# Expert activation with Silu and one VectorE product less, with reordered last steps and moved transposes

### What does this kernel compute?

```python
gu = xb @ w_up[e] + b_up[e]
g = jnp.minimum(gu[:, :D_FF], SWIGLU_LIMIT)
up = jnp.clip(gu[:, D_FF:], -SWIGLU_LIMIT, SWIGLU_LIMIT)
act = (up + 1.0) * g * jax.nn.sigmoid(SWIGLU_ALPHA * g)
return act @ w_down[e] + b_down[e]
...
# times the token's gate, summed over its experts, added to x
ple_gate = jax.nn.sigmoid(rmsnorm(x, g_ple_gate) @ w_ple_gate)
x = x + ple_gate * rmsnorm(p @ w_ple_proj, g_ple_post)
```

### What was edited?

Silu, with the scale ALPHA, gives ALPHA * g * sigmoid(ALPHA * g) in one instruction; the factor 1/ALPHA goes into the gates that weight the experts' rows, after the copy of the gates that weights the down biases. The product of clamped `up + 1` and `g` is gone. At the end the third part's sum reads TensorE's bank in place of ScalarE's copy, the copy follows the third sigmoid, and VectorE's scalings, sums and adds of the last three parts are interleaved. The last expert's four transposes of `turn_ahead(3)` move from ahead of its down product to behind it.

```diff
 # ScalarE, expert
-act.activation(ACTS[:, 2, :], ACTS[:, 0, :], ACT.Sigmoid, scale=ALPHA).then_inc(m["sig_set"], 1)
+act.activation(ACTS[:, 2, :], ACTS[:, 0, :], ACT.Silu, scale=ALPHA).then_inc(m["sig_set"], 1)
...
-act.activation(TABLE, SSQ[:, 0:1], ACT.Sigmoid)
+act.activation(TABLE, SSQ[:, 0:1], ACT.Silu)
 # ScalarE, the end
 gated(1)
+gated(2)
 keep(3, 6, GX)
-for i in (2, 3, 4):
-    gated(i)
+gated(3)
+gated(4)
 # VectorE, activate
-dve.wait_ge(m["dve_step"], n * 2 + 1)
-dve.scalar_tensor_tensor(ACTS[:, 1, :], ACTS[:, 1, :], 1.0, ACTS[:, 0, :], ALU.add,
-                         ALU.mult).then_inc(m["dve_step"], 1)
-dve.wait_ge(m["dve_step"], n * 2 + 2)
+dve.wait_ge(m["dve_step"], n + 1)
 dve.wait_ge(m["sig_set"], n + 1)
-dve.tensor_tensor(ACTS[:, 1, :], ACTS[:, 1, :], ACTS[:, 2, :], ALU.mult).then_inc(m["act_set"], 1)
+dve.scalar_tensor_tensor(ACTS[:, 1, :], ACTS[:, 1, :], 1.0, ACTS[:, 2, :], ALU.add,
+                         ALU.mult).then_inc(m["act_set"], 1)
 # VectorE, after the copy of the gates
+dve.wait_ge(S["gates_ready"], 1)
+st.did(dve.tensor_scalar(GATES, GATES, 1.0 / ALPHA, None, ALU.mult))
+st.settle()
 # VectorE, the end: finish(i) is now scaled(i) and added(i)
+dve.wait_ge(S["gp_full"], 6)
+dve.tensor_tensor(GSIG[:, 1, 512:], bank[GX][:, :], KEPT[1], ALU.add).then_inc(S["pg_sum"], 1)
+scaled(2, *FIRST_PARTS[2])
 dve.wait_ge(S["gp_read"], 4)
-dve.tensor_tensor(GSIG[:, 1, 512:], KEPT[1], KEPT[3], ALU.add).then_inc(S["pg_sum"], 1)
-finish(2, *FIRST_PARTS[2])
-for h in range(2):
-    cols = slice(256 * h, 256 * (h + 1))
-    dve.wait_ge(S["gp_full"], 7 + h)
-    dve.tensor_tensor(GSIG[:, 1, cols], bank[(UG, UU)[h]][:, 0:256], KEPT[3][:, cols], ALU.add).then_inc(S["pg_sum"], 1)
-    finish(3 + h, *FIRST_PARTS[3 + h])
+last_sum(0)
+added(2, *FIRST_PARTS[2])
+scaled(3, *FIRST_PARTS[3])
+last_sum(1)
+added(3, *FIRST_PARTS[3])
+finish(4, *FIRST_PARTS[4])
 # TensorE, down: behind the two halves of the down product instead of ahead of them
+if isinstance(n, int) and n == E - 1:
+    turn_ahead(3)
```

More of the change, by code:

```diff
@@ L1332, in inverse_roots, with scaled, added, finish @@
                 dve.reciprocal(RSTD[:, 4:6], RSTD[:, 4:6]).then_inc(S["x3_ms"], 1)
-            def finish(i, t, cols):
+            def scaled(i, t, cols):
                 dve.wait_ge(S["pg_sig"], i + 1)
                 dve.tensor_tensor(GSIG[:, t, cols], GSIG[:, t, cols], PLEV[:, t, cols], ALU.mult).then_inc(S["gate_set"], 1)
+            def added(i, t, cols):
                 dve.wait_ge(S["gate_set"], i + 1)
                 dve.tensor_tensor(GSIG[:, t, cols], GSIG[:, t, cols], X2[:, t, cols], ALU.add).then_inc(S["fin_set"], 1)
+            def finish(i, t, cols):
+                scaled(i, t, cols)
+                added(i, t, cols)
+            def last_sum(h):
+                cols = slice(256 * h, 256 * (h + 1))
+                dve.wait_ge(S["gp_full"], 7 + h)
+                dve.tensor_tensor(GSIG[:, 1, cols], bank[(UG, UU)[h]][:, 0:256], KEPT[3][:, cols], ALU.add).then_inc(S["pg_sum"], 1)
             dve.wait_ge(S["xt3_late"], 2)
@@ L1811, in down @@
                 last.then_inc(m["wt_full"], 1)
-                if isinstance(n, int) and n == E - 1:
-                    turn_ahead(3)
                 pe.wait_ge(m["at_set"], n + 1)
```

### What did one profiled run look like?

The page is one execution under the profiler, slowest core; times in us unless marked ns, Lnnn a source line. Parts: engine busy times, 40 slices in busy tenths (PEclk is TensorE's granted clock), DMA queues, the critical chain, the costliest instruction groups (busy, mean ns, idle before and its releaser), DMA issues.

```text
span 1171.1 us, 15742 instructions
## 1 busy us (share of the span) xinstructions
PE 1107.6 (95%) x6530; PEld 495.6 (42%) x6530; DVE 404.4 (35%) x854; ACT 175.5 (15%) x272; POOL 157.7 (13%) x167
## 2 busy tenths in 40 slices
PE   8999999999999999999999999999999998998997
PEld 4588787533333333333333333333333333333343
DVE  6547859442222222322132232222222221222325
ACT  2262012320000000000211111111111110111113
POOL 2995655300000000000000000000000000000014
PEclk9999999999999999999999999999999999999999
DMA  9932437799999999999999999999999999999981
GB/s 305 346 129 72 144 147 294 313 414 428 428 428 431 429 434 433 427 436 434 424 436 430 426 435 432 429 434 432 426 439 433 423 436 430 429 434 428 426 375 38
DMA packets 40047, 441.04 MB, mean 377 GB/s; under 512 B 9748, under 2 KB 10064, under 8 KB 22352
## 3 DMA queue, kind: packets, MB, share of 16 engines
q1 hardware_dynamic: 38800, 436.91, 88.7%
q0 software_dynamic: 1104, 3.67, 0.9%
q10 hardware_dynamic: 112, 0.02, 0.0%
HBM read 439.54 MB, written 1.05 MB: 376 GB/s over the span
## 4 chain that ended last, share of the span: by engine, by line
PE 82%; DMA 9%; DVE 6%; ACT 2%; issue 1%; SPq 0%; DVEq 0%
PE bank L1769 34%; PE bank L1824 18%; DMA ring<-in_w_up_dram 9%; PE bank L1449 7%; PE bank L1839 5%; PE bank L1464 4%; PE bank L1645 2%; PE bank L1609 2%; PE bank L1617 2%; PE bank L1806 2%; PE bank L1944 2%; DVE arena L1244 2%; DVE arena L1248 2%; DVE arena L1242 2%; ACT arena L821 1%
## 5 line engine op out<-in xcount | busy, mean ns | idle before, releaser
L1769 PE MATMUL bank<-ring,arena 128*64 128x512 f32 x2048 | 449.3, 596 | 7.1 <-DMA ring<-in_w_up_dram 6.9
L1769 PEld LDWEIGHTS bank<-ring,arena 128*64 128x64 f32 x2048 | 144.2, 137 | 306.8 <-issue 295.5
L1824 PE MATMUL bank<-ring,arena 128*64 128x512 f32 x1024 | 226.8, 595 | 16.6 <-ACT arena L821 14.8
L1266 DVE TENSOR_TENSOR arena<-arena,bank 128x512 f32<-128x512 f32 x128 | 79.5, 682 | 284.7 <-PE bank L1839 284.7
L1240 DVE TENSOR_SCALAR arena<-bank 128x512 f32<-128x512 f32 x32 | 22.1, 691 | 336.6 <-PE bank L1769 336.6
L1824 PEld LDWEIGHTS bank<-ring,arena 128*64 128x64 f32 x1024 | 71.8, 137 | 151.0 <-issue 139.3
L631 POOL TENSOR_TENSOR ring<-ring 128x2048 f32<-128x2048 f32 x1 | 4.5, 4527 | 903.7 <-DMA ring<-in_w_ple_gate_dram 903.7
L819 ACT ACTIVATE arena<-arena 128x512 f32<-128x512 f32 x32 | 20.2, 631 | 479.1 <-DVE arena L1240 479.1
L1449 PE MATMUL bank<-arena,ring 128*128 128x256 f32 x384 | 86.4, 382 | 0.0
L1449 PEld LDWEIGHTS bank<-arena,ring 128*128 128x128 f32 x384 | 71.8, 190 | 12.7 <-issue 3.5
L1839 PE MATMUL bank<-arena 64*128 64x512 f32 x256 | 63.5, 614 | 0.0
(11 more groups left out here) (279 smaller groups left out, 815.5 us busy)
## 6 DMA issues: line engine op xcount, KB each, us to landing
ring<-in_w_up_dram SPq DMA_DIRECT2D x40, 4096.0 KB, 26.0
ring<-in_w_down_dram SPq DMA_DIRECT2D x24, 4096.0 KB, 28.0
ring<-in_w_up_dram SPq DMA_DIRECT2D x45, 2048.0 KB, 18.6
ring<-in_w_down_dram SPq DMA_DIRECT2D x15, 2048.0 KB, 13.8
ring<-in_w_in_dram SPq DMA_DIRECT2D x7, 2048.0 KB, 15.8
ring<-in_w_up_dram SPq DMA_DIRECT2D x6, 1024.0 KB, 32.3
ring<-in_w_glu_dram SPq DMA_DIRECT2D x2, 2048.0 KB, 8.5
ring<-in_w_out_dram SPq DMA_DIRECT2D x2, 2048.0 KB, 7.7
```

What stands on the lines that cost most here:

```text
L1266: dve.tensor_tensor(part, part, bank[at][:, :], ALU.add).then_inc(m["sc_add"], 1)
L1769: last = pe.matmul(bank[UG + w][HALF * h:HALF * (h + 1), :].rearrange("p (m j) -> p m j", j=4), XS[:, k, :], columns[:, h, :, :], start=Fa ...
L1824: last = pe.matmul(bank[YB][HALF * c:HALF * (c + 1), :], ACTT[:, j, HALF * h:HALF * (h + 1)], piece[:, j, 512 * c:512 * (c + 1)], start=(h ...
```

### How fast was the old version?

| | |
|---|---|
| median of 3 runs | 1171.62 us (1171.6 to 1173.53) |
| the profiled execution's own time | 1172.86 us |
| its span in the profile | 1171.1 us |
| TensorE busy | 1107.6 us, 95% |
| VectorE busy | 404.4 us, 35% |
| ScalarE busy | 175.5 us, 15% |
| moved by DMA | 441.04 MB, 377 GB/s over the span |

### Faster or slower?

About level: a run takes 0.28% less time than it did.

| | before | after |
|---|---|---|
| median | 1172.56 us (9 runs, 1171.6 to 1173.99) | 1169.29 us (9 runs, 1168.84 to 1170.08) |
| the profiled execution's own time, its span | 1172.86, 1171.1 us | 1168.84, 1167.1 us |
| TensorE, VectorE, ScalarE busy | 1107.6, 404.4, 175.5 us | 1117.6, 386.4, 175.3 us |
| first to last clamp of `g` (32 experts) | 245.7 to 1123.9 us | 245.4 to 1122.4 us |
| start of the gate product | 1140.22 us | 1137.98 us |

The ratio is 0.9972, with a 95% interval of 0.9964 to 0.9981: 3.3 us less. The profiled pair lies 4.0 us apart; of these 2.24 us are there when the gate product starts and 1.75 us come after it.

A forecast was written before the change was run, and what follows sets the result against it. The prediction took weight transfers to pace the expert stage; 2.2 us from the last three activations plus 1.7 us from the last steps made 3.9 us off 1171.6, so 1167.7, likeliest 1168.0 with a late down weight, range 1165.8 to 1170.3 us.

The forecast's parts named there:

- The transfers swallow the gain of the earlier experts: Expert stage, 29 of 32 experts: the 0.72 us cut from each chain only becomes a longer wait for weights.
- From 1062.31 on the chain holds three activations and no transfer: End of the expert stage, after the last wait for weights: three activations shorter by 0.72 us each gain 2.2 us.
- a reserve of 0.3 us: Last three experts: a down weight landing late may take part of their gain, so 1168.0 us instead of 1167.7.
- The term of 2.2 us for the expert stage: Expert stage: 3 x 0.72 us gained by the three activations from 1062.31 us on.
- The last steps, 1.7 us: After TensorE's sixth product: replayed durations in the new order end the last add at about 1166.5 instead of 1168.2 us.
- The moved transposes: Last expert's transposes: hidden under one ScalarE copy before and another after the change, costing under 0.1 us.
- Silu's price: Each expert's activation: Silu runs beside VectorE's clamp, as Sigmoid did, and should be ready when that ends.
- The rival, tables loaded twice more per expert: Silu's table lacks Copy: two more 1.28 us loads per expert, 7.7 us in the last three; slower by over 0.2%: 0.05.

### Why the forecast of 1168.0 us was close, and which step of it failed

The main cause of the measured outcome: the weights' transfers pace the expert stage, and it takes up nearly all of the 23 us by which the change shortens TensorE's chain there. About 12 us of them became longer waits for weights (8.7 us before, 21.0 after, from 240 to 1120 us), and about 10 us slower matmuls, most of them behind such waits, at a lower granted clock (TensorE is busy for 1107.6 us before and 1117.6 after). About 3.3 us remain of 1172.6, against a forecast of 3.6. (Of the 1.3 us between 1168.0 and the median, 0.9 lie in the kernel before: 1172.56 us over nine runs, 1171.62 over the three that the forecast started from.) Measured alone, the activation gave 1.9 us and the reordered last steps with the moved transposes 1.5 us, with intervals of 0.7 to 2.8 and 0.6 to 2.9 us.

**The transfers swallow the gain of the earlier experts: right in the time, half right in where it goes.** The prediction said that for 29 of 32 experts the shorter activation only lengthens the wait for weights. The trace after has 432 and 431 GB/s at a DMA share of 1.00 in the stretches that had 431 and 429 before. With a second VectorE instruction of 0.46 us put back into experts 0 to 28 the kernel took 1168.9 us, no more than the 1169.3 of the full change. With about half of the weights' bytes in experts 6 to 31, the change is worth 23.1 us (1161.9 to 1138.8), 21.3 of them in the expert stage. But the waits grew by 12 us only; the slower matmuls were not foreseen. They did not set the time: with the instruction put back the clock was at 1.00 again, and the kernel as fast. The Trainium skill, DMA: Bandwidth & Descriptors, "Where 436 GB/s comes from", puts the ceiling of the ports into on-chip memory at 435.2 GB/s. The trace's 432 GB/s, over 100 us, agrees with that.

**"From 1062.31 on the chain holds three activations and no transfer": failed.** This held for the kernel before, and was carried over to the kernel after without asking when the last experts' weights land. In the kernel before TensorE came to the third piece of expert 31's up weights about 1117.8 us (7 us into an up product that began at 1110.82), and the transfer, issued at 1080.33, landed 36.1 us later, at 1116.4: a slack of 1.4 us. Two activations faster by 0.72 us use all of it. In the profile after, where TensorE also went on 1.65 us earlier in expert 29, it waits 1.1 us there, until 1116.06, and the gate product starts at 1137.98. The landing hardly moves with TensorE: in six profiles that piece was issued between 1077.95 and 1080.33 and landed between 1116.05 and 1116.5. Two other kernels with the fast activation also waited there, and their gate products start at 1137.97 and 1138.00, although they left expert 29 at 1061.92 and 1061.38 where the change left it at 1060.71. Of the three activations only the last lies behind that transfer; the first two are worth what the slack of the execution at hand was. The prediction kept a reserve of 0.3 us for a down weight that lands late; it was an up weight.

**The term of 2.2 us for the expert stage: near, by luck of the slack.** With the activation alone the kernel took 1170.6 us against 1172.5, 1.9 us less, with an interval of 0.7 to 2.8. For the very execution that the prediction read, its rule and the late landing come out alike: three activations ahead of 1140.22 is 1138.06, and the wait for expert 31's weights holds the gate product at 1137.98. The profiled pair has 2.24 us, but it flatters the forecast: the transfer that ends the wait in expert 29 landed 1.65 us earlier in the profile after. With the old activation kept, another execution had it as early, and its gate product began at 1138.88, so that the gain against that one is 0.9 us.

**The last steps, 1.7 us: right.** Replaying durations in the new order gave 1.7 us. From the start of the gate product to the end of the last add it takes 27.95 us before and 26.20 after, and 26.16 with the last steps and the transposes changed alone, which took 1171.0 us against 1172.5. The moved transposes were not measured by themselves; before and after they stand beside a copy of ScalarE of 0.60 us for which TensorE waits, and an estimate from the starts around these copies leaves them at most 0.1 us.

**Silu's price: right.** Silu takes 630 ns where Sigmoid took 631, and is done before VectorE's clamp ends. The rival, tables loaded twice more per expert, didn't come: 19 loads of 1283 ns stand at the activation before and after, none at the copies. The Trainium skill, ScalarE: Activation LUTs, "Table sets: the hidden batching unit", says that cheap functions such as copy are in every set. The trace agrees: ScalarE's copies of the transposed activation follow Silu with no load between.

What stays open: the medians of the kernel slowed in experts 29 and 30 (1169.3 us) and of the change are equal, but their intervals are wider than the 0.9 us at stake, so the wait in expert 31 is shown by the traces and not by these times. Their spread points the same way without proving it: with the activation alone the fastest run is only 1.0 us ahead of the fastest before (1170.09 of 10 runs, 1171.11 of 25) and the slowest 2.8 us (1171.80, 1174.59), as if there were less to gain where expert 29's transfer comes early. Why that transfer lands now at 1060.66 and now at 1062.31 is not known.

### What carries over to other kernels?

Where transfers pace a stage, a shorter chain of compute is worth only what lies behind the last landing, plus the slack ahead of it. So list, for the last few pieces, when each lands and when it is first read: the smallest gap caps what faster compute ahead of that piece can give, and the landings have to be asked for the kernel after, not read off the chain of the kernel before, which shows only the wait that bound there. The gain that is swallowed need not show up as waiting: here nearly half of it went into slower matmuls. Halving the bytes is a cheap way to see what a change of compute is worth when the transfers are out of the way.

### What did the runs show of the hardware that was not expected?

After a wait for weights TensorE at times runs slowly for a while. In the changed kernel six of its fifteen waits for weights, of 1.97 to 2.49 us, were followed by 32 matmuls that took 8.65 to 8.79 us instead of 7.09; behind another wait of 1.97 us they took 7.09. In the kernel before it was one of six waits. In the following stretches of the changed kernel TensorE idled 2.49 us before a down product that took 8.78 us: ahead of the wait, in it, from the product's start, and after (busy time of PE, PEld, DVE, ACT and POOL, then the granted clock, the DMA engines' share and GB/s; a share above 1.00 shows that so short a stretch is only roughly right for the transfers):

```profile
765.00:776.00 11.00, 10.99 (x95) 4.88 (x92) 2.73 (x4) 0.63 (x1) 0.00 (x0) 1.00 1.04 445
776.00:778.70 2.70, 0.29 (x3) 0.05 (x1) 0.56 (x3) 0.60 (x1) 0.00 (x0) 1.00 0.93 401
778.70:782.30 3.60, 3.52 (x12) 1.13 (x14) 0.00 (x0) 0.00 (x0) 0.00 (x0) 0.64 1.01 437
782.30:787.50 5.20, 5.20 (x26) 1.49 (x22) 0.00 (x0) 0.00 (x0) 0.00 (x0) 0.92 1.00 429
```

The granted clock is full before, 0.64 on average for 3.6 us, a mixture of the levels of 1.2 and 2.4 GHz, and 0.92 for the 5.2 us after. Here that cost nothing, as it came out of the next wait. Two kernels show it at the same up product. In the changed kernel it took 8.78 us behind a wait of 1.97 us, and the next wait for weights was 0.80 us. With the activation alone it took 7.09 us behind a wait of 2.00 us, and the next wait was 2.54 us. What such a stretch would cost behind the last landing was not measured.

An instruction put back costs what its form costs. The addition of 1 as a `tensor_scalar` from on-chip memory to on-chip memory took 427 ns, while the clamp of the same size, also a `tensor_scalar` but reading a bank, took 692. The rows are of the kernel with the instruction put back into experts 0 to 28 (columns: count | busy us, mean ns | idle before):

```profile
L1243 DVE TENSOR_SCALAR arena<-bank 128x512 f32<-128x512 f32 x32 | 22.1, 692 | 5.3 <-PE bank L1795 5.3
...
L1246 DVE TENSOR_SCALAR arena<-arena 128x512 f32<-128x512 f32 x29 | 12.4, 427 | 1.0
```

The Trainium skill, VectorE: DVE Perf Modes, "Mode 2×_2P — use both read ports for one tensor", says that an operation with a single tensor, in and out of on-chip memory, can read through both ports in float32 too, and one that reads a bank can't. The two rows agree with that; the other clamp, of `g`, which reads a bank too and has one operation like the addition, took 692 as well.
